# Both key halves of a pick spread by one set of matmuls into a pair of PSUM banks

**Trace summary.** The page is one execution under the profiler, slowest core; times in us unless marked ns, Lnnn a source line. Parts: engine busy times, 40 slices in busy tenths (PEclk is TensorE's granted clock), DMA queues, the critical chain, the costliest instruction groups (busy, mean ns, idle before and its releaser), DMA issues.

```text
span 3071.6 us, 42067 instructions
## 1 busy us (share of the span) xinstructions
PE 2930.0 (95%) x16729; PEld 2461.4 (80%) x16729; DVE 2079.5 (68%) x3121; ACT 1112.5 (36%) x1720; POOL 542.9 (18%) x524
## 2 busy tenths in 40 slices
PE   7999999999999999899999999999999989999993
PEld 7999999998878977798888889888889987444441
DVE  5677777777765455754445657996558999666667
ACT  2243444444445444554435553112126887000000
POOL 0000000000000000000000001324436556544444
PEclk9899999999999999999999999999999998999997
DMA  9977777777865643456333544999998888999998
GB/s 332 336 235 264 259 258 264 253 256 238 288 222 165 176 120 133 157 164 188 114 110 110 165 166 143 355 306 407 405 346 284 289 294 309 401 409 410 409 410 319
DMA packets 359299, 803.84 MB, mean 262 GB/s; under 512 B 40152, under 2 KB 99920, under 8 KB 358336
## 3 DMA queue, kind: packets, MB, share of 16 engines
q1 hardware_dynamic: 284480, 502.08, 48.4%
q0 software_dynamic: 74624, 299.08, 26.3%
HBM read 798.96 MB, written 2.10 MB: 261 GB/s over the span
## 4 chain that ended last, share of the span: by engine, by line
PE 73%; DMA 13%; DVE 6%; issue 3%; POOL 2%; ACT 2%; SPq 0%; DVEq 0%; ACTq 0%; POOLq 0%
PE ps L2004 16%; PE ps L2005 15%; PE ps L2006 15%; PE ps L2549 13%; DMA s<-in_up_rows,s 11%; DVE s L1959 3%; POOL s L714 2%; DMA s<-in_down_rows,s 2%; PE ps L2048 2%; PE ps L2429 1%; DVE s L1940 1%; PE ps L2624 1%; PE ps L2580 1%; PE ps L2594 1%; PE ps L2297 1%
## 5 line engine op out<-in xcount | busy, mean ns | idle before, releaser
L2004 PE MATMUL ps<-r,r 128*128 128x256 f32 (+1 forms) x3232 | 1048.4, 324 | 2.1 <-DVE r L1224 1.7
L2005 PE MATMUL ps<-r,r 128*128 128x256 f32 (+1 forms) x3232 | 1028.4, 318 | 0.0
L2006 PE MATMUL ps<-r,r 128*128 128x256 f32 (+1 forms) x3232 | 1028.1, 318 | 0.0
L1224 DVE TENSOR_TENSOR r<-s,r 128x1024 fp32r<-128x1024 f32 (+2 forms) x532 | 640.4, 1212 | 508.1 <-ACT r L729 507.9
L729 ACT CAST r<-s 128x1024 fp32r<-128x1024 f32 (+2 forms) x532 | 550.6, 1041 | 838.9 <-PE ps L2006 775.4
L2004 PEld LDWEIGHTS ps<-r,r 128*128 128x128 f32 x3232 | 622.3, 193 | 49.6 <-issue 9.1
L2005 PEld LDWEIGHTS ps<-r,r 128*128 128x128 f32 x3232 | 622.1, 192 | 43.2 <-issue 4.6
L2006 PEld LDWEIGHTS ps<-r,r 128*128 128x128 f32 x3232 | 621.3, 192 | 41.0
L1959 DVE SCALAR_TENSOR_TENSOR s<-s,s,s 128x1088 f32<-128x1088 f32 x256 | 345.9, 1351 | 161.3 <-DMA s<-in_up_rows,s 155.6
L1940 DVE CUSTOM_DVE_ANT_0 s<-s,s 128x1152 f32<-128x1152 f32 x256 | 345.5, 1353 | 109.4 <-DMA s<-in_down_rows,s 99.6
L2677 PE MATMUL ps<-s,big 128*128 128x480 f32 x1024 | 414.4, 568 | 0.0
(11 more groups left out here) (305 smaller groups left out, 2610.0 us busy)
## 6 DMA issues: line engine op xcount, KB each, us to landing
s<-in_ada_w SPq DMA_DIRECT2D x192, 512.0 KB, 5.5
s<-in_ret_w_in SPq DMA_DIRECT2D x128, 512.0 KB, 5.3
s<-in_up_blocks SPq DMA_DIRECT2D x128, 480.0 KB
s<-in_down_blocks SPq DMA_DIRECT2D x128, 448.0 KB
s<-in_w_in SPq DMA_DIRECT2D x96, 512.0 KB, 3.8
s<-in_ret_w_in SPq DMA_DIRECT2D x128, 256.0 KB, 3.9
s<-in_ret_w_out SPq DMA_DIRECT2D x64, 512.0 KB, 5.5
s<-in_mla_w_in SPq DMA_DIRECT2D x48, 512.0 KB, 4.2
```

The source lines that it names most:

```text
L1224: v.tensor_tensor(lo_of(w), raw_of(w), hi_of(w).bitcast(F), ALU.subtract).then_inc(*lo_made.to(w))
L2004: pe.matmul(o, lh, rh, start=start, stop=False, skip_group_check=True)
L2005: pe.matmul(o, lh, rl, start=False, stop=False, skip_group_check=True)
L2006: return pe.matmul(o, ll, rh, start=False, stop=stop, skip_group_check=True)
```

**Timings so far.**

- median of three runs: 3076.23 us (3073.36 to 3079.63)
- profiled execution, own time: 3073.36 us
- its span: 3071.6 us
- mean granted TensorE clock: 0.972 of full speed
- busy share TensorE / VectorE / ScalarE / GpSimd: 95% / 68% / 36% / 18%
- DMA: 803.84 MB, mean 262 GB/s
- chain that ended last: TensorE 73%, DMA 13%, VectorE 6%

**Reference program.**

```python
def peer(x, w_query, sub_keys, expert_down, expert_up):
    ...
    i1 = jnp.take_along_axis(idx[..., 0, :], top_c // PEER_TOPK, axis=-1)
    i2 = jnp.take_along_axis(idx[..., 1, :], top_c % PEER_TOPK, axis=-1)
    experts = (i1 * PEER_N_KEYS + i2).reshape(T, PEER_HEADS * PEER_TOPK)
    gates = jax.nn.softmax(top_vals, axis=-1).reshape(T, PEER_HEADS * PEER_TOPK).astype(x.dtype)
    ...
    def block(args):
        xc, ec, gc = args
        u = jnp.take(expert_down, ec, axis=0)
        hdn = jax.nn.gelu(jnp.einsum('ted,td->te', u, xc))
        vsel = jnp.take(expert_up, ec, axis=0)
        return jnp.einsum('te,ted->td', gc * hdn, vsel)
```

**Modification.** For tile 0 the two key halves of a step are spread by one set of four matmuls of 256 columns (`flat(EFR[0])`) in place of two sets of four with 128 columns. They go to a pair of banks (1 and 2 for even steps, 6 and 7 for odd ones), each with two tokens, both halves side by side. ScalarE and VectorE read their half through a strided view. The pair comes free on `multiplied`, where the second half's bank came free on `spread_read`. In tile 0 TensorE's program has `add_picked` ahead of `pick_rows` instead of behind it. Tile 0's picks move to rows 146 to 184 (before: 139 to 182), tile 1's picks, the coefficient steps and two smaller VectorE steps two rows later. Tile 1's picking is otherwise the same.

```diff
--- before.py
+++ after.py
@@ -590,12 +590,7 @@
 
 
         SUMS = bank[5][:, 0:128]
-
-        def second_bank(t, q):
-            return 2 if t or q % 2 == 0 else 6
-
-        def first_half_bank(t, q):
-            return 1 if t or q % 2 else 0
+        BOTH = [ps[:, b:b + 2, :].rearrange("p b (k h i) -> p (b k) h i", k=2, h=2) for b in (1, 6)]
         BANK_OF = {(x, p): 4 + p % 2 if x == "N0" else (6, 7, 0, 1)[p] if x == "C" else p for x, p in pairs}
         GATE_BANK, FOX_BANK = (4, 6, 4, 6), (0, 2, 4, 6, 0, 2)
 
@@ -629,8 +624,8 @@
 
         down_rows, up_rows, down_blocks, up_blocks = A["down_rows"], A["up_rows"], A["down_blocks"], A["up_blocks"]
 
-        PICK_AT = [139 + 7 * q // 5 for q in range(32)] + [185 + 2 * q for q in range(32)]
-        HOT_AT = [190 + 2 * q for q in range(29)] + [248, 250]
+        PICK_AT = [146 + 5 * q // 4 for q in range(32)] + [187 + 2 * q for q in range(32)]
+        HOT_AT = [192 + 2 * q for q in range(29)] + [250, 252]
 
 
         def sync(sp):
@@ -1117,7 +1112,11 @@
                 s.wait_ge(*spread.at((t, q)))
                 if fours.index((t, q)) >= 2:
                     s.wait_ge(*rows_picked.at(fours[32 * t + q - 2]))
-                s.activation(o, bank[second_bank(t, q)], ACT.Abs, bias=NEG).then_inc(*spread_read.to((t, q)))
+                if t:
+                    r = s.activation(o, bank[2], ACT.Abs, bias=NEG)
+                else:
+                    r = s.activation(PH[q % 2], BOTH[q % 2][:, :, 1, :], ACT.Abs, bias=NEG)
+                r.then_inc(*spread_read.to((t, q)))
                 s.wait_ge(*spread_read.at((t, q)))
                 s.activation(o, o, ACT.Relu, scale=-1.0, bias=1.0).then_inc(*pick_hot.to((t, q)))
 
@@ -1905,8 +1904,13 @@
                     v.memset(WINDOW[:, 127:128], 1.0).then_inc(*steps.to())
                     v.wait_ge(*steps.at())
                 v.wait_ge(*rows_copied.at((t, q)))
-                v.scalar_tensor_tensor(out=o, in0=bank[first_half_bank(t, q)], scalar=POS, in1=o, op0=ALU.is_equal,
-                                       op1=ALU.mult).then_inc(*multiplied.to((t, q)))
+                if t:
+                    r = v.scalar_tensor_tensor(out=o, in0=bank[1], scalar=POS, in1=o, op0=ALU.is_equal, op1=ALU.mult)
+                else:
+                    o4 = o.rearrange("p (k i) -> p k i", k=4)
+                    r = v.scalar_tensor_tensor(out=o4, in0=BOTH[q % 2][:, :, 0, :], scalar=POS, in1=o4, op0=ALU.is_equal,
+                                               op1=ALU.mult)
+                r.then_inc(*multiplied.to((t, q)))
 
             def hidden(t):
 
@@ -1941,9 +1945,9 @@
                                        HD[t][:, j:j + 1]).then_inc(*rows_used.to(n))
                 if n in (64, 100):
                     gates((64, 100).index(n))
-                if n == 186:
+                if n == 188:
                     hidden(0)
-                if n == 188:
+                if n == 190:
                     coefficients(0)
                 if n in HOT_AT:
                     first_ones(0, HOT_AT.index(n))
@@ -2556,13 +2560,21 @@
 
                 if q == 0:
                     pe.wait_ge(*picks_rounded.at(t))
-                b = second_bank(t, q)
-                take(b)
+                if t == 0:
+                    b = (1, 6)[q % 2]
+                    take(b)
+                    for k in range(4):
+                        r = pe.matmul(flat(BOTH[q % 2][:, k]), IDR[:, 4 * q + k:4 * q + k + 1].broadcast_to([128, 128]),
+                                      flat(EFR[0]), start=True, stop=True)
+                    r.then_inc(*spread.to((t, q)))
+                    free[b] = free[b + 1] = multiplied.at((t, q))
+                    return
+                take(2)
                 for k in range(4):
-                    r = pe.matmul(bank[b][:, k * 128:(k + 1) * 128], IDR[:, 4 * q + k:4 * q + k + 1].broadcast_to([128, 128]),
+                    r = pe.matmul(bank[2][:, k * 128:(k + 1) * 128], IDR[:, 4 * q + k:4 * q + k + 1].broadcast_to([128, 128]),
                                   EFR[t][:, 1, :], start=True, stop=True)
                 r.then_inc(*spread.to((t, q)))
-                free[b] = spread_read.at((t, q))
+                free[2] = spread_read.at((t, q))
 
             def less(t, q, p, b):
 
@@ -2573,18 +2585,20 @@
 
             def pick_rows(t, q):
 
-                b, b1 = 3 + q % 2, first_half_bank(t, q)
+                b = 3 + q % 2
                 take(b)
                 pe.wait_ge(*pick_hot.at((t, q)))
                 for k in range(4):
-                    pe.matmul(bank[b][:, k * 128:(k + 1) * 128], DH[:, 128 * t + 4 * q + k, :], PH[q % 2][:, k, :],
+                    r = pe.matmul(bank[b][:, k * 128:(k + 1) * 128], DH[:, 128 * t + 4 * q + k, :], PH[q % 2][:, k, :],
                               start=True, stop=True)
-                take(b1)
-                for k in range(4):
-                    r = pe.matmul(bank[b1][:, k * 128:(k + 1) * 128], IDR[:, 4 * q + k:4 * q + k + 1].broadcast_to([128, 128]),
-                                  EFR[t][:, 0, :], start=True, stop=True)
+                if t:
+                    take(1)
+                    for k in range(4):
+                        r = pe.matmul(bank[1][:, k * 128:(k + 1) * 128], IDR[:, 4 * q + k:4 * q + k + 1].broadcast_to([128, 128]),
+                                      EFR[t][:, 0, :], start=True, stop=True)
+                    free[1] = multiplied.at((t, q))
                 r.then_inc(*rows_picked.to((t, q)))
-                free[b1], free[b] = multiplied.at((t, q)), rows_copied.at((t, q))
+                free[b] = rows_copied.at((t, q))
 
             def add_picked(t, q):
 
@@ -2632,9 +2646,9 @@
             for q in range(32):
                 if q < 31:
                     spread_(0, q + 1)
-                pick_rows(0, q)
                 if q >= 2:
                     add_picked(0, q - 2)
+                pick_rows(0, q)
             spread_(1, 0)
             add_picked(0, 30)
             for q in range(32):
```

**Effect.** Slower: a run takes 1.1% more time than it did.

The changed kernel took 3109.61 us (median of four runs, 3108.47 to 3112.62) against 3074.8 us for the kernel before (median of four, 3072.83 to 3079.63): a ratio of 1.0112, interval 1.0095 to 1.013. The profiled execution took 3110.51 us with a span of 3108.7 us, 37.1 us more than the span before.

A forecast was written before the change was run, and what follows sets the result against it. Tile 0's picks were taken to run in series, stalling VectorE: 2298.2 + 31 steps x 3.94 (122) + 0.75 + 3.0 = 2424.0 us, 35 later than 2388.7. Less perhaps 2 us, +33 gave 3109 us, range 3088 to 3142.

The forecast's parts named there:

- Main step, the ring: Tile 0's picks: each waits for the last through TensorE, ScalarE and VectorE in series, 3.94 us a step, 31 steps 122 us.
- the wide spread: TensorE's spread of both halves in tile 0's pick step, taken as 0.50 us at least of the 3.94 us.
- The row pick: TensorE's pick of rows behind spread and add in tile 0's step, taken as 1.11 us to its last end.
- TensorE's spared work: Four short matmul starts fewer per step in tile 0, about 0.5 us of TensorE, which the row stream did not wait for.
- The later rows of the picks: Tile 0's picks start after row 146, at 2298.2 us; the sum gives the later rows no separate cost.
- The delay when row 186 is done: End of tile 0's picking: row 186 done at 2424.0 us against 2388.7 before, 35 us later.
- the time at which row 146 ends: Start of tile 0's pick steps: 2282.8 + 7 x 2.2 = 2298.2 us.
- What comes back later: Second tile's stage: perhaps 2 us shorter, as two rows that waited for gathers hide picks; behind it nothing comes back.
- the 33 us that were forecast: Whole kernel: the delay left at the end, behind saturated transfers that could fetch nothing sooner, +33 us.
- a lower TensorE clock: High side, tile 0's picks: TensorE idling a third of each step may get a lower clock, lengthening the loop; no size given.
- The way to the other side: VectorE's work after picks and gather latency hide the loop; 4.1 us waiting returns, kernel near 3070 us; faster given 0.08.

**Why the prediction was right.**

The kernel became 1.1% slower because of a ring of waits in tile 0's picking. With the change the pair of PSUM banks comes free only after VectorE's multiply, the spread for the step after next asks for it, and that spread stands in TensorE's in-order program ahead of the row pick of the next multiply. Each multiply therefore waits for the last one by way of spread, add and row pick on TensorE (`spread_`, `add_picked`, `pick_rows`) and the copy of the picked rows on ScalarE: 3.98 us a step in the steady state (mean of 31 steps 4.04) in place of 2.90. VectorE did the same 73 us of work in 127 us instead of 87.

- Main step, the ring: it was said that a multiply can't start before the last one has gone round, in 3.94 us. It measured 3.98. The largest miss among its terms was the wide spread, put at 0.50 us "at least" from the narrow one; its four matmuls of 256 columns held the add back for 0.58 us. The row pick was put at 1.11 us, the figure in the row of the kernel before for the add, and took 1.06, so that part of the miss cancelled. That the ring is the cause is shown from both sides: with a third pair of banks, and wide spread, strided reads and late rows all kept, the step was 2.70 us and the kernel 3074.37 us, the same as before (ratio 0.9994, 0.9981 to 1.0007); with nothing but the late release put into the kernel before, it took 3092.97 us in place of 3075.4.
- TensorE's spared work was said to lie off the path. It does: two spreads of about 0.50 us became one of 0.58, by an estimate from these two figures 13 us less over 32 steps, and with the ring opened by a third pair no difference from the kernel before could be measured, though TensorE was busy for 80.5 of 87 us in that stretch of the kernel before.
- The later rows of the picks came into the sum only as the start of the steps, with no cost of their own. Moving them back alone gave 3106.84 us in place of 3109.61, with the step still 3.98 us.
- The delay when row 186 is done was said to be 35 us and measured 41.1 (2429.8 against 2388.7 us). Two terms were too small: the step (3.94 for a mean of 4.04, 3.1 us over 31, of which 1.9 are one step at the lower clock) and the time at which row 146 ends (2298.2 for 2300.8 us; the rows ahead of it waited for their gathers, one of them for 2.31 us).
- What comes back later was put at 2 us, in the second tile's stage. From row 186 to the end of the span the delay fell from 41.1 to 37.1 us, so 4 came back: 1.5 by the last row, and 2.5 behind it, where none had been forecast. Both are within the spread of the kernel before (3072.83 to 3079.63 us).
- That 3109 us met 3109.61 is in part luck. Errors of opposite sign met in the delay (35 for 41.1 us) and in what comes back, and the kernel before measured 3074.8 us where the forecast had started from 3076.23; the 33 us that were forecast and the 34.8 us between the medians lie closer together than the steps do.
- On the high side a lower TensorE clock was feared, which would lengthen the ring. It came for the first two steps only. TensorE had waited 13.34 us for the first multiply, was granted 0.50 (1.2 GHz) from 2302 to 2310 us, and these steps took 4.39 and 5.92 us, the second 1.94 more than the steps behind it. From 2312 to 2428 us the granted clock was 1.00 (2.4 GHz), though TensorE idled for 1.46 us in every step, and the step was 3.98 us. So the lower clock lengthened the second step by those 1.94 us; what it cost the first, which has no add in it, was not measured apart. The 3.98 us of the other steps are the ring at full clock.
- The way to the other side, that VectorE's and the gathers' own waits hide the ring, failed by size: VectorE has one row of 1.35 us between most multiplies and stood idle for 1.96 us behind it.

The order of add and row pick within the ring was worth less than its duration: with the row pick ahead again the add's 0.89 us left the ring and the step fell by only 0.54 us to 3.44, because ScalarE's one-hot work, ahead of the copy in its program, then ended last (3097.02 us).

The Trainium skill, in "Perfetto Trace Analysis", section "Matmuls", advises to let independent matmul groups rotate through different PSUM banks, so that emptying one overlaps the next group's matmuls. The traces agree for three pairs, which nearly overlapped (over tile 0's steps TensorE's spread waited 12.9 us for the multiply); two pairs in rotation, each held until the multiply, did not (55.7 us).

**What to carry to other kernels.**

When buffers are merged, the merged one is held until its last reader is done. Count how many steps lie between its taking and that reader, and have one more buffer than that, or the rotation becomes a ring: here a pair was taken right behind one multiply and held until the second multiply after it, and two pairs made a ring where three did not. That the count holds elsewhere is argued from this one case. Look for the ring in program order too: on an in-order engine a wait for a late release holds up everything behind it, here (by 1.46 us a step) the very work that the next release depends on. A ring's step is the sum of durations in single rows of the profile, and shows in the trace as every engine idle for part of each step and waiting for the one before it, with a period that repeats to a hundredth or two.

**What was not expected of the hardware.**

With the picks back at their rows of before, and the ring still closed, TensorE was granted its full clock (1.00, 2.4 GHz) over 87 us in which it idled about 1.5 us in every step of 3.98 and was busy for 54.9 us. With three pairs of banks it was busy for more of its time (78.3 of the same 87 us) and was granted 0.96. There the timeline has a row pick of nearly twice its usual length, 1.92 in place of 1.06 us; the granted clock was 0.50 (1.2 GHz) from 2336 to 2338 us:

```profile
2333.88 0.71 PE L2568 MATMUL ps<-r 128*128 128x256 f32 x4 [2.09 <-DVE s L1911]
```

```profile
2335.44 1.92 PE L2593 MATMUL ps<-s,big 128*128 128x128 f32 x8
```

Before it TensorE had worked without a gap from 2322.5 to 2331.8 us and then idled for 2.09 us, once. Of these two stretches the busier one lost the clock.
